# The gate and up bias of a mixture of experts as four products on four groups of 32 array rows

### Which function is being tuned?

```python
def _expert_block(args):
    xb, e = args
    gu = xb @ wgu[e] + bgu[e]
    gate = jnp.minimum(gu[:, :D_EXPERT], SWIGLU_LIMIT)
    up = jnp.clip(gu[:, D_EXPERT:], -SWIGLU_LIMIT, SWIGLU_LIMIT)
    hdn = (up + 1.0) * gate * jax.nn.sigmoid(gate * SWIGLU_ALPHA)
    return hdn @ wd[e] + bd[e]
```

### Which lines change?

The bias is laid out in four groups of partitions, at 0, 32, 64 and 96: group n holds the three parts of columns 512 n to 512 n + 511 in its first three rows and zeros in the other 29. `three16` has ones in rows 0 to 2 of each group. Product n takes only the 32 rows of its group, and writes bank n as before. The load of an expert's bias becomes four transfers, and the counts that wait for it change with them; the buffer is a quarter as wide, and one memset clears it instead of two. The path for experts with over 96 rows is changed likewise.

```diff
-    m[:NB, M_ONE3:M_ONE3 + P] = 1
+    for n in range(4):
+        m[32 * n:32 * n + NB, M_ONE3:M_ONE3 + P] = 1
...
-        gu_bias = sb("gu_bias", [P, 2 * F], BF16)
+        gu_bias = sb("gu_bias", [P, BANK], BF16)
...
         def gate_up_bias(m=MC):
             for n in range(4):
-                last = nc.tensor.matmul(ps_gu[0:m, n, :], three16[:, 0:m], gu_bias[:, n * BANK:(n + 1) * BANK],
-                                        start=True, stop=False)
+                last = nc.tensor.matmul(ps_gu[0:m, n, :], three16[32 * n:32 * n + 32, 0:m],
+                                        gu_bias[32 * n:32 * n + 32, :], start=True, stop=False)
             return last
...
             def load_gu_bias(e):
-                sp.dma_start(gu_bias[0:NB, :], gub_dram[:, e, :]).then_inc(gub_landed, 16)
+                for n in range(4):
+                    sp.dma_start(gu_bias[32 * n:32 * n + NB, :], gub_dram[:, e, n * BANK:(n + 1) * BANK])\
+                        .then_inc(gub_landed, 16)
...
-                    sp.wait_ge(zeros_set, 2)
+                    sp.wait_ge(zeros_set, 1)
...
-            nc.gpsimd.memset(gu_bias[:, 0:F], 0.0).then_inc(zeros_set, 1)
-            nc.gpsimd.memset(gu_bias[:, F:], 0.0).then_inc(zeros_set, 1)
+            nc.gpsimd.memset(gu_bias[:], 0.0).then_inc(zeros_set, 1)
...
-                pe.wait_ge(gub_landed, e * 16 + 16)
+                pe.wait_ge(gub_landed, e * 64 + 64)
```

More of the change, by code:

```diff
@@ L538, in _ @@
                             sp.wait_ge(x_free, q)
-                            sp.dma_start(gu_bias[0:NB, :], gub_dram[:, e, :]).then_inc(x_weights, 16)
+                            for n in range(4):
+                                sp.dma_start(gu_bias[32 * n:32 * n + NB, :], gub_dram[:, e, n * BANK:(n + 1) * BANK])\
+                                    .then_inc(x_weights, 16)
                             for k in range(KD):
@@ L795, in _ @@
             pool.wait_ge(gidx_ready, 3)
-            pool.wait_ge(zeros_set, 3)
+            pool.wait_ge(zeros_set, 2)
             gather().then_inc(xg_landed, 16)
@@ L1446, in _ @@
                         turn_slots(xg[:]).then_inc(x_turned, 1)
-                        pe.wait_ge(x_weights, q * (16 * (KD + 2)))
+                        pe.wait_ge(x_weights, q * (16 * (KD + 5)))
                         pe.wait_ge(x_xt, q)
```

### Where does the old version spend its time?

One profiled execution on the slowest core, in us unless ns is written; L12 is line 12 of the kernel. 1 busy time (PEld: TensorE's weight loads), 2 busy tenths in 40 slices (PEclk: granted clock), 3 DMA queues, 4 the chain that ended last, 5 costly groups with the idle time before them and its releaser, 6 DMA issues.

```text
span 1258.6 us, 17875 instructions
## 1 busy us (share of the span) xinstructions
PE 1206.6 (96%) x5678; PEld 975.8 (78%) x5679; DVE 1092.4 (87%) x819; ACT 866.0 (69%) x544; POOL 223.8 (18%) x113
## 2 busy tenths in 40 slices
PE   9889999999999999999999999999999999999970
PEld 6847888888888888888888888888888888888860
DVE  3768999999999999999999999999999999999865
ACT  2326777777777777777777777777777777777751
POOL 0100022222211122222211122222211022222112
PEclk8759999999999999999999999999999999999995
DMA  9757999999999999999999999999999999999813
GB/s 341 286 192 281 374 368 358 367 374 384 363 355 396 379 355 393 377 373 367 371 366 357 354 393 362 369 366 375 352 403 366 393 379 362 372 374 355 297 45 141
DMA packets 87370, 435.30 MB, mean 346 GB/s; under 512 B 12735, under 2 KB 14271, under 8 KB 54582
## 3 DMA queue, kind: packets, MB, share of 16 engines
q1 hardware_dynamic: 75632, 413.82, 86.4%
q0 software_dynamic: 8896, 17.02, 5.9%
q10 hardware_dynamic: 2822, 4.23, 1.0%
HBM read 419.56 MB, written 15.81 MB: 346 GB/s over the span
## 4 chain that ended last, share of the span: by engine, by line
PE 93%; DVE 4%; DMA 2%; ACT 1%; issue 0%; SPq 0%; POOLq 0%; ACTq 0%
PE ps_gu L387 19%; PE ps_gu L388 18%; PE ps_gu L390 18%; PE ps_y L405 9%; PE ps_y L407 9%; PE ps_y L411 9%; PE ps_t L364 3%; PE ps_gu L372 2%; DMA xin<-in_x 1%; PE ps_gu L1364 1%; DMA acc_rows<-y,sidx 1%; DVE h L940 1%; DVE stats L914 1%; PE ps_t L1309 1%; PE ps_y L1309 0%
## 5 line engine op out<-in xcount | busy, mean ns | idle before, releaser
L975 DVE TENSOR_TENSOR low<-gu_ring,high 128x2048 fp32r<-128x2048 f32 x260 | 595.2, 2290 | 68.2 <-ACT high L579 65.3
L579 ACT ACTIVATE high<-gu_ring 128x2048 fp32r<-128x2048 f32 x260 | 498.7, 1919 | 170.9 <-PE ps_gu L390 140.8
L387 PE MATMUL ps_gu<-high,xt_high 128*128 128x512 f32 x1024 | 411.1, 402 | 0.9 <-DVE xt_low L1092 0.7
L388 PE MATMUL ps_gu<-low,xt_high 128*128 128x512 f32 x1024 | 399.6, 390 | 0.0
L975 DVE TENSOR_TENSOR low<-wd_ring,high 128x2048 fp32r<-128x2048 f32 x124 | 283.8, 2289 | 35.5 <-ACT high L579 35.5
L579 ACT ACTIVATE high<-wd_ring 128x2048 fp32r<-128x2048 f32 x124 | 237.7, 1918 | 74.8 <-PE ps_gu L390 74.8
L390 PE MATMUL ps_gu<-high,xt_low 128*128 128x512 f32 x1024 | 274.2, 390 | 0.0
L387 PEld LDWEIGHTS ps_gu<-high,xt_high 128*128 128x128 f32 x1024 | 192.7, 188 | 43.4 <-DVE xt_low L1092 2.1
L390 PEld LDWEIGHTS ps_gu<-high,xt_low 128*128 128x128 f32 x1024 | 192.2, 188 | 40.9
L388 PEld LDWEIGHTS ps_gu<-low,xt_high 128*128 128x128 f32 x1024 | 192.7, 188 | 38.0
L759 POOL DMA_INDIRECT xg<-h_rows,gidx x32 | 60.7, 1896 | 851.4 <-issue 851.4
(11 more groups left out here) (149 smaller groups left out, 626.0 us busy)
## 6 DMA issues: line engine op xcount, KB each, us to landing
gu_ring<-in_moe_wgu SPq DMA_DIRECT2D x256, 1024.0 KB, 7.3
wd_ring<-in_moe_wd SPq DMA_DIRECT2D x124, 1024.0 KB, 7.4
gu_ring<-in_moe_wd SPq DMA_DIRECT2D x4, 1024.0 KB, 9.6
acc_rows<-h ACTq DMA_DIRECT2D x5, 512.0 KB, 5.1
xin<-in_x SPq DMA_DIRECT2D x4, 512.0 KB, 11.9
h_rows<-h SPq DMA_DIRECT2D x4, 512.0 KB, 3.5
xin<-acc_rows SPq DMA_DIRECT2D x4, 512.0 KB, 5.2
out_rows<-h SPq DMA_DIRECT2D x4, 512.0 KB, 2.6
```

What stands on the lines that cost most here:

```text
L387: nc.tensor.matmul(ps_gu[0:MC, n, :], xt_high[:, k, :], high[:, s, cols], start=False, stop=False)
L388: nc.tensor.matmul(ps_gu[0:MC, n, :], xt_high[:, k, :], low[:, s, cols], start=False, stop=False)
L579: nc.scalar.activation(high[:, ring_slot(e, unit), :], raw(e, unit), ACT.Copy).then_inc(high_ready, 1)
L975: nc.vector.tensor_tensor(low[:, s, :], raw(e, unit), high[:, s, :].bitcast(F32), ALU.subtract)\
```

### What were the times without the change?

| | before |
|---|---|
| median of 3 runs | 1260.96 us (1256.5 to 1261.59) |
| profiled execution, its time | 1260.4 us |
| profiled execution, its span | 1258.6 us |
| TensorE matmul, busy | 1206.6 us (96%) |
| TensorE weight load, busy | 975.8 us (78%) |
| VectorE, busy | 1092.4 us (87%) |
| ScalarE, busy | 866.0 us (69%) |
| TensorE's share of the chain that ended last | 93% |
| bias products (`ps_gu L372`) in that chain | 2% |
| mean DMA rate over the span | 346 GB/s |

### What was expected?

The prediction took TensorE to bound the kernel in the expert loop. The bias group falling from 0.88 to 0.33 us saves 0.55 us x 32 = 17.6 us, with nothing for the transfers, giving 1243.5 us, range 1238 to 1258.

### What happened to the run time?

Change in run time: -0.65%.

The changed kernel takes 1252.73 us (median of 8 runs, 1250.66 to 1254.98) beside 1261.09 us (8 runs, 1256.5 to 1265.87) of the kernel before: a ratio of 0.9935, 95% interval 0.9917 to 0.9953. It is faster by about 8 us, under half of the 17.6 us that were forecast.

What follows compares the result with a forecast made beforehand.

Steps and rivals of the forecast that it cites:

- TensorE bounds the loop: Expert loop: TensorE's products follow without a wait, 35.30 us per expert; the other engines wait for it, so savings shorten the kernel.
- The group of four at 0.33 us: Four bias products of each expert: streaming at once, they take 0.33 us instead of 0.88 us, nearer the 0.22 us best case.
- a case in which the weight loads follow each other 98 ns apart: Bias group: loads, not streams, set the pace; the group takes 0.51 us, saving 0.37 us per expert, 12 us in all.
- The saving of 0.55 us for each expert: Bias group in TensorE's chain: its shortening comes off each expert's time, 0.55 us per expert, 17.6 us in all.
- The factor of 32: Expert rounds: 128 bias products make 32 rounds, each counted with the full 0.55 us saving.
- The way to the other side: Array drains before and after part-row products: no gain, two 0.22 us bubbles per expert, 14 us lost, 1275 us; slower: chance 0.07.
- The bias load as four transfers: Bias load of each expert: four small transfers instead of one, refilled a whole expert ahead, cost put at nothing.

### Why was the prediction wrong?

The forecast was 1243.5 us, 17.6 us less than before, with a range of 1238 to 1258. The kernel takes 1252.73 us: inside the range, but 8.4 us less than before, which is under half of the forecast. The direction was right, and the products do stream at once, but the term of the sum was too large.

**The main cause of the gain, and of its size.** The four bias products stream at once, which takes them from 0.88 to 0.33 us in each expert of the steady loop. Of those 0.55 us, 0.20 us come back in the next product: its weight load, on all 128 rows, now starts only when the products on 32 rows have streamed, 0.33 us after they started. The steady period of an expert fell from 35.30 to 34.93 us, by 0.37 us.

**TensorE bounds the loop: right.** It was busy in 35.30 of 35.30 us before and is busy in 34.93 of 34.93 us now, and a period shorter by 0.37 us is what the chain's own pieces give: 0.88 + 0.23 = 1.11 us before and 0.33 + 0.43 = 0.76 us after, 0.35 us less; the other 0.02 us is not placed. No other engine and no DMA came in the way. These are two of the changed kernel's periods (PE, PEld, DVE, ACT, POOL busy, then granted clock, DMA share, GB/s):

```profile
606.14:641.07 34.93, 34.93 (x173) 28.54 (x172) 31.98 (x23) 26.23 (x16) 6.45 (x3) 1.00 1.01 386
571.21:606.14 34.93, 34.93 (x173) 28.54 (x172) 31.99 (x23) 26.24 (x16) 6.36 (x3) 1.00 1.01 379
```

**The group of four at 0.33 us: right in size.** The chain shows just that. It is one stream of 0.22 us, about 0.01 us for the later three starts, and 0.09 us by which the group starts later behind the last down product. With the group issued twice the period grew by 0.21 us, one stream. The forecast also priced a case in which the weight loads follow each other 98 ns apart, for a saving of 0.37 us in each expert. That the measured saving has the same size is chance: the four loads lay within 0.10 us together. The Trainium skill, "TensorE: Matmul & The Clock Gate", section "Measured speedup vs the span model", has a speedup of 3.07 for four products of 32 rows and 512 columns; by this trace it is 0.88 / 0.33 = 2.7 for the group, and (0.88 + 0.23) / (0.33 + 0.43) = 1.5 with the product behind it.

**The saving of 0.55 us for each expert: the step that failed.** It priced the group alone and took the product behind it as unchanged. Before, that product's weight load of 0.19 us ran under the bias products. Now it starts only when they have streamed, after 0.23 us of idle time, and stands bare in the chain: 0.43 us instead of 0.23 us. That the boundary is what costs was shown with the four products all on rows 0 to 31, in the kernel before: nothing can stream at once there, the next product took 0.43 us as well, the group 0.96 us instead of 0.88 us, the period rose from 35.30 to 35.56 us, and the time to 1271.03 us, by 0.83%. By its period the boundary costs 0.26 us there. In the changed kernel the price is 0.09 us ahead of the group and 0.20 us behind it, 0.29 us, and the gain for each expert 3 x 0.22 - 0.29 = 0.37 us. The Trainium skill, "TensorEngine Tiling (Array Packing)", section "Key Properties", says: "Changing tiling mode (not just tile) drains the TensorE". The traces agree in that time is lost at both changes, 0.09 us on the way in and 0.20 us on the way out.

**The factor of 32: two too many.** In experts 0 and 1 the bias stands in a pause. TensorE has its activations only later, and what the bias gives back becomes waiting. The first lines are the kernel before, the next the kernel after; the last row of each pair is the product behind the bias, with its wait:

```profile
86.38 1.86 PE L372 MATMUL ps_gu<-gu_bias,three 128*128 128x512 bf16 x4
88.40 0.79 PE L387 MATMUL ps_gu<-high,xt_high 128*128 128x512 f32 x1 [0.16 <-DVE xt_low L1092]
```

```profile
85.79 0.61 PE L373 MATMUL ps_gu<-gu_bias,three 32*128 32x512 bf16 x4
87.81 0.80 PE L388 MATMUL ps_gu<-high,xt_high 128*128 128x512 f32 x1 [1.40 <-DVE xt_low L1096]
```

Bias start to product start is 2.02 us in both, and in expert 1 it is 1.60 us in both. So 30 experts count, for 30 x 0.37 = 11.1 us.

**What is left, some 2 to 3 us, goes with a lower clock, whose cause stays open.** Against those 11.1 us stand 8.4 us by the medians and 1258.6 - 1249.3 = 9.3 us by the spans of the profiled executions. In the trace after, expert 2 starts 1.8 us later than in the first trace before (152.0 beside 150.2 us), and that is where nearly all the rest of the difference lies. More of this front part ran at half the TensorE clock (1.2 instead of 2.4 GHz). Over the first 150 us the granted clock was 0.83 in two traces of the kernel before, 0.81 in two of the kernel after, and 0.78 to 0.81 in four more with bias products on 32 rows. Over whole runs it was 0.964 to 0.967 in 24 runs of the kernel before and 0.961 to 0.963 in 12 of the kernel after, so it is not the chance of single traces. A clock of 0.81 instead of 0.83 over 150 us is 6 us more at half speed; full products follow each other there every 0.43 us instead of every 0.23 us, so it costs some 3 us at most. This is an estimate.

Which part of the change does it is not shown. With the wide buffer and its two memsets put back the time stayed (1251.43 beside 1251.48 us). With only the four products put on rows 0 to 31, in the kernel before, the clock was 0.962 to 0.964, and the time rose by 11.0 us, of which the period gives 30 x 0.26 = 7.8 us. With the change made for all experts but 0 and 1, whose bias products stayed on all rows, the kernel gained 10.45 us, near the full 11.1 us, at a clock of 0.965 or 0.966 in four of six runs. Both speak for the 32-row products in the first experts. But each of these differences is known to about 2 us only, and the one trace of that last kernel, of a run with a clock of 0.963, looks like the kernel after: a half-speed stretch from 115.4 to 118.8 us and expert 2 at 151.8 us.

**The way to the other side.** The rival was that the array drains around such products, so that the four gain nothing and the kernel loses 14 us. Half of it was real: time is lost on both sides of the group. But the four do stream at once, and one stream in place of four (0.66 us) outweighs the boundary (0.29 us).

**The bias load as four transfers: nothing in the steady experts, as forecast.** After the change the bias products waited for no transfer, the chain's own pieces give the period without it, and with the single transfer kept and the products on one group the boundary cost the same 0.20 us behind the group. No run changed the transfers alone, so a part in the front of the kernel is not ruled out.

### What carries over to other kernels?

Products on few rows, moved to separate row groups and banks, do stream together; before it is counted, take off the boundary on both sides, here 0.29 us for each group of products. With streams of 0.22 us a group of two would earn 0.22 - 0.29, so nothing, by these numbers, and only a group of three or four pays; it is an estimate, as no group of two was run. A term that is multiplied by the number of rounds must be looked up in the first rounds too, where the engine may be waiting anyway.

### What did the runs show of the hardware?

- Four weight loads of 91 ns each, to four groups of 32 rows, all lie within 0.10 us; their four products of 512 columns start within 10 ns of each other.
- A product on 32 rows lasts about as long as one on 128 (385 beside 379 ns), and four on the same 32 rows follow each other as four on all rows do (0.96 us beside 0.88 us, the boundary included).
- In the steady experts the weight load for all rows behind the bias hid under bias products on all rows, but never under those on 32 rows: 0.20 us more for the product behind, with four at once, four in a row on one group, or eight of them.
- The granted clock at the start of the program fell differently in two executions of one and the same kernel: at half speed from 11.0 to 17.8, from 21.2 to 24.6 and from 48.5 to 89.5 us in one, from 10.9 to 14.3, from 45.0 to 89.4 and from 113.3 to 116.7 us in the other. Expert 0 started at 86.4 and at 83.5 us. So where one stretch lies says little; the mean granted clock of many runs told the two kernels apart (0.964 to 0.967 beside 0.961 to 0.963).
